# Moving seventeen depthwise-convolution taps from VectorE to TensorE in a one-core hybrid decoder step

## Chip, core and metric

One core of one Trainium2 chip runs the whole program in one launch. The metric is the device time of that core in microseconds (us). PE is TensorE, DVE VectorE, ACT ScalarE, POOL GpSimd and SP the engine whose queue issues most transfers.

## What is computed

Two layers of a decoder trunk for a prompt of 512 positions and 8 x 4 sampled positions (544 rows in all, 1024 channels). The change lies in layer 0, whose mixer has two branches that are joined by an output projection:

```
proj = h @ w_in
a_in, q, k, v, fg = split(proj)              # 2*512, 512, 512, 512, 8 columns
glu  = val * sigmoid(gate)
conv = depthwise_conv(concat(hist, glu), conv_w)     # 31 taps, 512 channels
y    = silu(layer_norm(conv + conv_b))
s    = q @ k^T * scale + f_q - f_k, causal           # 8 heads of 64
att  = softmax(s) @ v                                # prompt: 512 x 512 per head
x    = x + concat(y, att) @ w_out
```

The 32 sampled rows attend to cached pages of keys and values as well. Behind the mixer come a squared-ReLU MLP, a second layer (a chunked spatial-gating mixer) and a second MLP.

## The kernel before

It is written by hand for the five engines: each engine has one program in a fixed order, and semaphores (`wait_ge`, `then_inc`) are all that ties them together. An engine that waits holds up everything behind it in its own program.

Layer 0 goes through these stages. PE projects the GLU columns (8 tiles) and then queries, keys and values in 30 steps `m` (6 column blocks of 5 row tiles). Then come the prompt's attention **items**: 32 of them, `s` = 0 to 31, each one head and one block of 128 queries against the 128 to 512 keys before it. Items 0 to 9 run inside the last projection steps (table `ITEMS`); items 10 to 31 run alone, in loops `for s in range(FIRST_ALONE, ...)` that PE, ACT and DVE each have. After them PE turns the cached key pages (`turn_pages`) for the sampled rows, and then does the output projection.

For one item the work goes round three engines:

- PE `scores(s)` (L957 and the mask product L959), two or three items ahead of the rest of the slot
- DVE `maximum(s)` (L2015), ACT `exponent(s)` (L1491), DVE `share(s)` (a reciprocal L2021 and the multiply L2023)
- PE `turn_probs(s)` (transposes L969), ACT `copy_probs(s)` (L1501), and for each second item PE `values(t)` (L987)

Each head pair ends with `pair_hi` (ACT L1506) and `pair_lo` (DVE L2028). Scores alternate between PSUM banks 2 and 3 up to item 13; from item 14 on bank 6 is one of three. Bank 6 holds the cumulated forget values until DVE `forget_rows` (L2037, L2041) has read them in the slot of item 10, so `scores(14)` has `pe.wait_ge(smp_ok, 1)`.

The convolution runs on DVE in 124 steps (4 channel blocks `c` of 31 taps), one `scalar_tensor_tensor` of 128 x 512 each (L1932), strewn over the program by hand: `CONV_GLU` and `CONV_NAT` say how many follow each GLU tile and each projection step (`CONV_NAT` ends in 5, 4: five after step 28, four after step 29), and `CONV_ATT = 1` puts one into each lone slot until all are done. Two interleaved `lanes` keep neighbouring steps on different channel blocks.

The LayerNorm of the convolution needs sums over channels, which PE makes with a matrix of ones (`channel_sums`, L1004): the mean after item `LN_MEAN` = 25, the variance after item `LN_VAR` = 30. DVE `centre` (L2049) and ACT `conv_square` (L1519) stand two and three slots behind the mean. ACT loads the square root's table behind item 30 (L1569) and takes the root (L1571) behind the last item.

POOL stores the values (L737, L739) when all are projected, and then clears the room for the sampled queries (`q_all`, L743), which ACT `sample_prep` fills from item 12 on. SP fetches cached pages: keys 0 to 2 early, values 0 to 3 behind `prep_done` and the scores, keys 3 and later behind the last of these (L552).

Of the kernel before, what the change touches and what calls it, by code (L numbers as in the profile page):

```python
# [32 lines left out]
CONV_GLU = (0, 0, 4, 5, 6, 5, 6, 2)  # L33
CONV_NAT = (3, 2, 4, 0, 4, 0, 3, 3, 2, 4,
            3, 2, 0, 2, 3, 0, 2, 3, 2, 3,
            4, 3, 3, 3, 5, 4, 5, 4, 5, 4)
CONV_ATT = 1
CONV_LEAD = 10
SAMPLED_AT = {3: 0, 5: 1, 12: 2, 15: 3}
ITEMS = {3: (0,), 4: (1, 2), 5: (3,), 6: (4, 5), 7: (6,), 8: (7, 8), 9: (9,)}  # L40
FIRST_ALONE = 10
LN_MEAN, LN_VAR = 25, 30

SGU_VAR = 3

P = 128
# [38 lines left out]
def build(nc, i, o):  # L85
# [78 lines left out]
    with ExitStack() as ctx:  # L164
# [108 lines left out]
        nf_T = at("nf_T", [H * NB, KS], F32, zone_nb + 1024)  # L273
        kn_T = at("kn_T", [P, PAIRS, NS], F32, zone_nb + 2176)
        assert 2688 <= 3 * 4 * 4 * (HD + 2) and 2 * TB <= 5120
        kc_T = [at(f"kc_T{s}", [P, PAIRS, NEWC], F32, reg2 + (4096 * s + 5120 if s < 3 else 2 * KT * TB - 6144))
                for s in range(4)]
        K_SLOTS = (zone_t, zone_t + 4096, zone_gs, zone_glu, zone_glu + 4096)
# [44 lines left out]

        ps = ctx.enter_context(nc.psum_tensor("ps", [P, 8, 512], F32))

        V_STEPS = CT * TAPS
        PAGE_BANK = ((3, 4), (2, 5))
        MIX_BANK, MIX_BANK_S = (2, 4, 5), (3, 6, 7)
        OUT_PAIR = (1, 0, 3, 1, 0, 1, 0, 1)
# [117 lines left out]
        rn_sqrt = sem("rn_sqrt")  # L447
        logT_ok, log_T, fg_done, z_ok, ln_ok, logf_ok = sem("logT_ok"), sem("log_T"), sem("fg_done"), sem("z_ok"), sem("ln_ok"), sem("logf_ok")
        fc_done, fc_ok = sem("fc_done"), sem("fc_ok")
        sig_done, glu_done, conv_done = sem("sig_done"), sem("glu_done"), sem("conv_done")  # L450
        glu_nT, glu_nat_ok = sem("glu_nT"), sem("glu_nat_ok")
        s_done, max_done, exp_done, p_ready, pT_done, pT_evac = (sem("s_done"), sem("max_done"), sem("exp_done"),
# [185 lines left out]
        def _(pool):  # L638
# [92 lines left out]
            for m in range(4 * TT):  # L731
                forget_columns(m)
                if m - 1 >= 2 * TT:
                    store_keys(m - 1)
            store_keys(4 * TT - 1)
            pool.wait_ge(v_evac, 2 * TT)
            pool.dma_start(o["v_prompt"][0, 0].rearrange("(t p) h d -> p t (h d)", p=P),  # L737
                           v_nat[:, 1:TT, :]).then_inc(v_stored, 16)
            pool.dma_start(o["v_sample"][0].rearrange("b q h d -> (b q) (h d)"), v_nat[0:NS, 0, :]).then_inc(v_stored, 16)  # L739

            pool.wait_ge(nat_done, 6 * TT)
            pool.wait_ge(s_done, 2 * QT)
            pool.memset(q_all[:, :, NS:T], 0.0).then_inc(bd_zero, 1)  # L743

            pool.wait_ge(ml_done, 1)
            pool.wait_ge(tile_done, ordinal(N_OUT))
# [47 lines left out]
        def _(pe):  # L794
# [228 lines left out]
            for m in range(6 * TT):  # L1023
# [28 lines left out]
                for s in ITEMS.get(m - 4 * TT, ()):  # L1052
                    item_slot(s)

            for s in range(FIRST_ALONE, n_items):
                item_slot(s)
                if s == LN_MEAN:
                    pe.wait_ge(conv_done, V_STEPS)
                    pe.wait_ge(psum_red, CT)
                    pe.wait_ge(v_evac, 2 * TT)  # L1060
                    channel_sums(c_f, mean_done)
                if s == LN_VAR:
                    pe.wait_ge(squared, CT)
                    channel_sums(cs_f, var_done)
# [298 lines left out]
        def _(act):  # L1363
# [191 lines left out]
            for n in range(N_OUT - 2, N_OUT):  # L1555
                split_hi(n % 4, n + 4)

            for s in range(FIRST_ALONE, H * QT):
                item_slot(s)
                if 12 <= s < 12 + H:  # L1560
                    if s == 12:
                        act.wait_ge(bd_zero, 1)
                        act.wait_ge(smp_ok, 1)
                    sample_prep(s - 12)
                if s in (LN_MEAN + 3, LN_MEAN + 4):
                    conv_square(2 * (s - LN_MEAN - 3))
                    conv_square(2 * (s - LN_MEAN - 3) + 1)
                if s == H * QT - 2:
                    act.activation(soft[:, 3, 0:1], eps[:, 0:1], ACT.Sqrt)  # L1569
# [264 lines left out]
        def _(dve):  # L1834
# [77 lines left out]
                dve.tensor_tensor(gate[:, 3, :], gate[:, 3, :], gate[:, 2, :], ALU.subtract).then_inc(logT_ok, 1)  # L1912


            lanes = [(c, tap) for c in (0, 2) for tap in range(TAPS)], [(c, tap) for c in (1, 3) for tap in range(TAPS)]
            turn = lanes[0][:CONV_LEAD] + [u for pair in zip(lanes[1], lanes[0][CONV_LEAD:]) for u in pair]
            turn += lanes[1][len(lanes[0]) - CONV_LEAD:]
            place = {u: at_ for at_, u in enumerate(turn)}
            assert len(turn) == V_STEPS

            def conv(steps):

                for u in range(next_step[0], min(next_step[0] + steps, V_STEPS)):
# [147 lines left out]
            for m in range(6 * TT):  # L2071
# [18 lines left out]
                    sampled_taps(SAMPLED_AT[m])  # L2090
                conv(CONV_NAT[m])

            for s in range(FIRST_ALONE, H * QT):
                item_slot(s)
                if s == FIRST_ALONE:
                    forget_rows()
                conv(CONV_ATT)
                if s in (LN_MEAN + 2, LN_MEAN + 3):
                    centre(2 * (s - LN_MEAN - 2))
                    centre(2 * (s - LN_MEAN - 2) + 1)  # L2100
            assert next_step[0] >= V_STEPS
            for n in range(N_OUT, N_OUT + 3):
                split_lo(n, n)
            dve.wait_ge(root_done, 1)
# [382 lines left out]
```

## Time and profile before

| what | value |
|---|---|
| time, median of 3 runs | 1243.57 us (1240.55 to 1243.95) |
| the profiled execution: its time, its span | 1243.86 us, 1242.2 us |
| mean granted clock of PE in it | 0.989 |
| PE busy | 1199.2 us (97%) |
| weight loads busy | 1160.6 us (93%) |
| DVE busy | 855.9 us (69%) |
| ACT busy | 605.3 us (49%) |
| POOL busy | 64.9 us (5%) |

The span is the time from the first to the last instruction; the rest of the device time lies around it. A busy PE is not PE at its peak, since matmuls are pipelined and a slower clock also shows as busy. Shares are averages over all stages; the stage of the lone items takes only some 55 us of the 1242.

### The profile page before, as it was taken

What the parts mean: (1) busy time and instruction counts of PE and PEld (TensorE: products, weight loads), DVE (VectorE), ACT (ScalarE), POOL (GpSimd) and SP (SyncE); (2) the same over time, 40 slices, a digit from 0 to 9 for tenths busy, and PEclk for the clock granted to TensorE, in tenths of its full rate; (3) what the DMA queues carried; (4) which work ended last, traced back from release to release, by engine and by line L of the source; (5) the groups of instructions that cost most, each with busy time, mean ns of one, the idle gap of its engine ahead of it and who ended that gap; (6) DMA issues with size and microseconds to landing.
All of it is one profiled execution on the core that took longest, in us unless ns stands there. A gap on an engine that the chain in (4) does not pass through costs nothing.

```text
span 1242.2 us, 23180 instructions
## 1 busy us (share of the span) xinstructions
PE 1199.2 (97%) x9394; PEld 1160.6 (93%) x9394; DVE 855.9 (69%) x1416; ACT 605.3 (49%) x1176; POOL 64.9 (5%) x111
## 2 busy tenths in 40 slices
PE   6999998999899999999999999989999999999998
PEld 5999886679899999999999999989999999999998
DVE  5798888766985684684686635668965855856852
ACT  5726654654564273373373424535752642642641
POOL 4010300000000000000000021030000000000000
PEclk9999998999999999999999999999999999999999
DMA  5322231253133143143132122222251241341412
GB/s 161 105 84 72 68 122 37 87 169 136 35 123 116 34 150 104 43 148 102 55 116 69 58 91 91 69 74 68 68 167 38 76 163 35 106 133 35 134 37 73
DMA packets 111777, 113.41 MB, mean 91 GB/s; under 512 B 6430, under 2 KB 105898, under 8 KB 111663
## 3 DMA queue, kind: packets, MB, share of 16 engines
q1 hardware_dynamic: 110111, 107.50, 26.8%
q0 software_dynamic: 1472, 4.41, 1.1%
q8 instruction: 75, 1.23, 0.4%
q14 instruction: 31, 0.25, 0.1%
q10 hardware_dynamic: 88, 0.02, 0.0%
HBM read 107.18 MB, written 5.16 MB: 90 GB/s over the span
## 4 chain that ended last, share of the span: by engine, by line
PE 85%; DVE 8%; ACT 3%; issue 1%; DMA 1%; POOL 1%; SPq 0%; ACTq 0%; DVEq 0%
PE ps L1270 31%; PE ps L1246 26%; PE ps L805 15%; PE ps L1044 5%; PE ps L957 1%; DMA w_raw<-in_w_in_ab 1%; PE ps L1165 1%; DVE w_lo L1843 1%; PE ps L987 1%; DVE c_f L1932 1%; DVE w_lo L2223 1%; PE ps L1004 1%; PE ps L969 1%; POOL A_lo L779 1%; DVE a_f L2460 1%
## 5 line engine op out<-in xcount | busy, mean ns | idle before, releaser
L1636 ACT ACTIVATE w_hi<-w_raw 128x512 fp32r<-128x512 f32 x320 | 197.5, 626 | 234.5 <-PE ps L1270 177.6
L2223 DVE TENSOR_TENSOR w_lo<-w_raw,w_hi 128x512 fp32r<-128x512 f32 x320 | 215.0, 686 | 11.9 <-ACT w_hi L1636 11.8
L1270 PE MATMUL ps<-A_hi,w_hi 128*128 128x272 f32 x1024 | 212.2, 288 | 0.0
L1270 PE MATMUL ps<-A_lo,w_hi 128*128 128x272 f32 x1024 | 212.0, 288 | 0.0
L1270 PE MATMUL ps<-A_hi,w_lo 128*128 128x272 f32 x1024 | 211.2, 288 | 0.0
L1270 PEld LDWEIGHTS ps<-A_hi,w_hi 128*128 128x128 f32 x1024 | 160.9, 188 | 0.1
L2382 DVE TENSOR_TENSOR t_f<-ps,r_all 128x544 f32<-128x544 f32 x64 | 46.4, 724 | 166.2 <-PE ps L1270 166.2
L1270 PEld LDWEIGHTS ps<-A_hi,w_lo 128*128 128x128 f32 x1024 | 160.9, 188 | 0.0
L1270 PEld LDWEIGHTS ps<-A_lo,w_hi 128*128 128x128 f32 x1024 | 159.9, 189 | 0.0
L1246 PE MATMUL ps<-B_lo,w_hi 128*128 128x272 f32 x512 | 147.7, 288 | 0.0
L1246 PE MATMUL ps<-B_hi,w_lo 128*128 128x272 f32 x512 | 147.6, 288 | 0.0
L1246 PE MATMUL ps<-B_hi,w_hi 128*128 128x272 f32 x512 | 147.4, 288 | 0.0
L1246 PE MATMUL ps<-t_h,w_hi 128*128 128x272 f32 x384 | 112.3, 293 | 5.8 <-DVE w_lo L2223 5.8
L1246 PE MATMUL ps<-t_l,w_hi 128*128 128x272 f32 x384 | 111.9, 291 | 0.0
L1246 PE MATMUL ps<-t_h,w_lo 128*128 128x272 f32 x384 | 111.3, 290 | 0.0
L1246 PEld LDWEIGHTS ps<-B_hi,w_lo 128*128 128x128 f32 x512 | 96.4, 188 | 0.0
L1246 PEld LDWEIGHTS ps<-B_hi,w_hi 128*128 128x128 f32 x512 | 96.4, 188 | 0.0
L1246 PEld LDWEIGHTS ps<-B_lo,w_hi 128*128 128x128 f32 x512 | 96.3, 188 | 0.0
L1932 DVE SCALAR_TENSOR_TENSOR c_f<-glu_p,conv_wT,c_f 128x512 f32<-128x512 f32 x120 | 83.4, 743 | 0.2
L805 PE MATMUL ps<-A_hi,w_hi 128*128 128x272 f32 x352 | 75.4, 296 | 8.2 <-DVE xT L1875 4.3
L1246 PEld LDWEIGHTS ps<-t_h,w_hi 128*128 128x128 f32 x384 | 73.0, 190 | 6.3 <-DVE w_lo L2223 6.2
L805 PE MATMUL ps<-A_lo,w_hi 128*128 128x272 f32 x352 | 74.1, 292 | 0.0
(337 smaller groups left out, 2446.6 us busy)
## 6 DMA issues: line engine op xcount, KB each, us to landing
w_raw<-in_w_ff_up SPq DMA_DIRECT2D x64, 512.0 KB, 4.7
w_raw<-in_w_ff_down SPq DMA_DIRECT2D x64, 512.0 KB, 5.2
w_raw<-in_w_in_ab SPq DMA_DIRECT2D x20, 512.0 KB, 4.7
w_raw<-in_w_in_c SPq DMA_DIRECT2D x16, 512.0 KB, 4.5
w_raw<-in_w_out_ab SPq DMA_DIRECT2D x8, 512.0 KB, 4.8
k_pg<-in_cache_k SPq DMA_DIRECT2D x16, 256.0 KB, 4.2
v_pg<-in_cache_v SPq DMA_DIRECT2D x16, 256.0 KB, 3.3
w_raw<-in_w_out_c SPq DMA_DIRECT2D x8, 512.0 KB, 4.4
```

The costliest lines, as they stand in the source:

```text
L779: pool.tensor_tensor(A_lo[:, k, :], a_f[:, k % 2, :], A_hi[:, k, :].bitcast(F32), ALU.subtract)\
L805: mm = pe.matmul(ps[:, 2 * s + half, 0:HALF], wt[:, j % 4, k, :], mv[:, k, half * HALF:(half + 1) * HALF], start=(k == 0 and at_ == 0), st ...
L957: pe.matmul(ps[:, bank, 0:n], qT[0:HD + 2, h, NS + P * q:NS + P * q + P], kT[0:HD + 2, h, NS:NS + n], start=True, stop=False, skip_group_c ...
L969: mm = pe.transpose(ps[:, 4 + s % 2, P * j:P * j + P], prob[:, s % 3, P * j:P * j + P], ident[:, :])
L987: mm = pe.matmul(ps[HD * even:HD * even + HD, 7, P * q:P * q + P], v_nat[:, 1 + j, HD * h:HD * h + HD], pT[(2 * t + even) % 6][:, P * j:P ...
L1044: mm = pe.matmul(nat_ps(m), mv[:, k, c0:c0 + P], wt[:, s:s + 2, k, :], start=(k == 0 and at_ == 0), stop=(k == KT - 1 and at_ == 2))
L1246: mm = pe.matmul(ps[:, product_bank((name, u)), 0:HALF], wt[:, k, :], mv[:, k, :], start=(name in ("p1", "p2", "p5") and k == 0 and at_ == 0),
L1270: mm = pe.matmul(down_banks(u)[:, half, :], wt[:, k % KH, :], mv[:, k, half * HALF:(half + 1) * HALF], start=(k == 0 and at_ == 0), stop=( ...
L1636: act.activation(ring(w_hi, q), half_source(q), ACT.Copy).then_inc(fh_done, 1)
L1932: dve.scalar_tensor_tensor(out=c_f[:, c, NS:T], in0=glu_p[:, c, tap:tap + S], scalar=conv_wT[:, c, tap:tap + 1], in1=c_f[:, c, NS:T], op0= ...
L2223: dve.tensor_tensor(ring(w_lo, q), half_source(q), ring(w_hi, q).bitcast(F32), ALU.subtract)\
L2382: dve.tensor_tensor(two(t1_f[:, 1, :]), down_banks(j), two(r_all[:, :]), ALU.mult).then_inc(dn_evac, 1)
```

## The change

- The last 8 taps of channel block 2 and the last 9 of block 3 leave DVE. For each, ACT makes a diagonal matrix of the tap's 128 weights (`tap_diagonal`: the identity, scaled by the weights), two in each lone slot from item 10 on; PE multiplies the shifted GLU rows by it (`tap_product`), two in each lone slot from item 11 on, and adds the products up in PSUM banks 0 and 1. DVE adds each bank to its channel block once, behind items 16 and 20 (`add_taps`).
- The DVE steps left are 107. `CONV_NAT` ends in 3, 0 where it had 5, 4, and no convolution step remains among the lone items, where there were 11.
- `LN_MEAN`, `LN_VAR` go from 25, 30 to 22, 27; `centre` and `conv_square` go with them.
- On POOL the clearing of `q_all` moves ahead of the two stores of the values, and waits for the first eight scores only.

The diagonals lie where the projection's input was (first half of `A_hi`), which is free until the LayerNorm's result is written there.

```diff
-            3, 2, 0, 2, 3, 0, 2, 3, 2, 3,
-            4, 3, 3, 3, 5, 4, 5, 4, 5, 4)
-CONV_ATT = 1
+            4, 3, 3, 3, 5, 4, 5, 4, 3, 0)
+PE_TAPS = 17
+ADD_AT = {16: 2, 20: 3}
-LN_MEAN, LN_VAR = 25, 30
+LN_MEAN, LN_VAR = 22, 27
...
-        V_STEPS = CT * TAPS
+        V_STEPS = CT * TAPS - PE_TAPS + 2
+        pe_taps = ([(2, tap) for tap in range(TAPS - PE_TAPS // 2, TAPS)] +
+                   [(3, tap) for tap in range(TAPS - (PE_TAPS + 1) // 2, TAPS)])
...
             store_keys(4 * TT - 1)
+            pool.wait_ge(s_done, 2 * QT)
+            pool.memset(q_all[:, :, NS:T], 0.0).then_inc(bd_zero, 1)
             pool.wait_ge(v_evac, 2 * TT)
...
-            pool.wait_ge(nat_done, 6 * TT)
-            pool.wait_ge(s_done, 2 * QT)
-            pool.memset(q_all[:, :, NS:T], 0.0).then_inc(bd_zero, 1)
...
+            def tap_product(u):
+                c, tap = pe_taps[u]
+                pe.wait_ge(diag_ok, u + 1)
...
+                last = u + 1 == PE_TAPS or pe_taps[u + 1][0] != c
+                mm = pe.matmul(ps[:, c - 2, :], diag[:, u, :], glu_p[:, c, tap:tap + S],
+                               start=(u == 0 or pe_taps[u - 1][0] != c), stop=last)
+                if last:
+                    mm.then_inc(taps_done, 1)
...
             for s in range(FIRST_ALONE, n_items):
                 item_slot(s)
+                for u in range(2 * (s - FIRST_ALONE - 1), min(PE_TAPS, 2 * (s - FIRST_ALONE))):
+                    if s > FIRST_ALONE:
+                        tap_product(u)
...
+            def tap_diagonal(u):
+                c, tap = pe_taps[u]
+                if u == 0:
+                    act.wait_ge(nat_done, 6 * TT)
+                    act.wait_ge(vec_ok, 2)
+                act.activation(diag[:, u, :], ident[:, :], ACT.Copy, scale=conv_wT[:, c, tap:tap + 1]).then_inc(diag_ok, 1)
...
+                for u in range(2 * (s - FIRST_ALONE), min(PE_TAPS, 2 * (s - FIRST_ALONE) + 2)):
+                    tap_diagonal(u)
...
+            def add_taps(c):
+                dve.wait_ge(taps_done, c - 1)
+                dve.wait_ge(conv_done, V_STEPS - 2)
+                dve.tensor_tensor(c_f[:, c, NS:T], ps[:, c - 2, :], c_f[:, c, NS:T], ALU.add).then_inc(conv_done, 1)
...
-                conv(CONV_ATT)
+                if s in ADD_AT:
+                    add_taps(ADD_AT[s])
```

PE's program at the lone items 11 and 12, before (a row is an instruction or a run of equal ones: line, operation, output <- inputs):

```order
L957 MATMUL ps<-kT,qT 128x384
L959 MATMUL ps<-mask_b,ident_b 128x128
L957 MATMUL ps<-kT,qT 128x512
L959 MATMUL ps<-mask_b,ident_b 128x128
L969 MATMUL ps<-ident,prob 128x128 x2
L957 MATMUL ps<-kT,qT 128x512
L959 MATMUL ps<-mask_b,ident_b 128x128
L969 MATMUL ps<-ident,prob 128x128 x3
```

The same place after the change:

```order
L962 MATMUL ps<-kT,qT 128x384
L964 MATMUL ps<-mask_b,ident_b 128x128
L962 MATMUL ps<-kT,qT 128x512
L964 MATMUL ps<-mask_b,ident_b 128x128
L974 MATMUL ps<-ident,prob 128x128 x2
L1068 MATMUL ps<-glu_p,diag 128x512 x2
L962 MATMUL ps<-kT,qT 128x512
L964 MATMUL ps<-mask_b,ident_b 128x128
L974 MATMUL ps<-ident,prob 128x128 x3
```

Two tap products of 512 columns stand behind the transposes of item 11, and so on through item 18, with one behind item 19; the scores of the next item come after them.

PE's program where the variance is summed, before (items 29 and 30, then the transposes of item 31):

```order
L969 MATMUL ps<-ident,prob 128x128 x7
L987 MATMUL ps<-pT_109,v_nat 64x128
L987 MATMUL ps<-pT_110,v_nat 64x128
...
L1004 MATMUL ps<-cs_f,ones 128x272 x8
L969 MATMUL ps<-ident,prob 128x128 x4
```

After the change (items 27 and 28, around the scores of items 30 and 31):

```order
L962 MATMUL ps<-kT,qT 128x512
L964 MATMUL ps<-mask_b,ident_b 128x128
L974 MATMUL ps<-ident,prob 128x128 x2
L1009 MATMUL ps<-cs_f,ones 128x272 x8
L962 MATMUL ps<-kT,qT 128x512
L964 MATMUL ps<-mask_b,ident_b 128x128
L974 MATMUL ps<-ident,prob 128x128 x3
```

The variance sums stand ahead of the last scores, where they stood behind item 30's values and ahead of the last transposes.

## Rows read from the trace of the kernel before

**Rows 1.** The page's chain that ended last, shares of the span by engine.

```profile
PE 85%; DVE 8%; ACT 3%; issue 1%; DMA 1%; POOL 1%; SPq 0%; ACTq 0%; DVEq 0%
```

**Rows 2.** Windows: length, then busy PE, PEld, DVE, ACT, POOL, clock, DMA, GB/s.

```profile
200.00:205.00 5.00, 2.75 (x12) 1.22 (x12) 4.92 (x8) 3.39 (x9) 2.19 (x3) 1.00 0.61 223
205.00:207.30 2.30, 0.00 (x0) 0.00 (x0) 2.27 (x8) 0.67 (x2) 0.00 (x0) 0.56 0.00 0
207.30:222.30 15.00, 14.99 (x67) 10.15 (x69) 10.70 (x28) 7.95 (x30) 0.00 (x0) 0.50 0.00 1
222.30:235.00 12.70, 11.38 (x93) 7.39 (x89) 10.87 (x30) 8.98 (x32) 0.00 (x0) 1.00 0.35 126
```

**Rows 3.** Timeline of PE: the start of scores 14 (start, length, instruction, wait).

```profile
207.31 2.08 PE L957 MATMUL ps<-kT,qT 66*128 66x512 f32 x2 [2.89 <-DVE self_q L2041]
```

**Rows 4.** Timeline of DVE from step 29 to `forget_rows`.

```profile
200.35 1.99 DVE L2023 TENSOR_SCALAR prob<-prob,soft 128x256 f32<-128x256 f32 x1
...
202.86 2.72 DVE L1932 SCALAR_TENSOR_TENSOR c_f<-glu_p,conv_wT,c_f 128x512 f32<-128x512 f32 x4
...
205.97 0.15 DVE L2021 RECIPROCAL soft<-soft 128x1 f32<-128x1 f32 x1
206.15 0.35 DVE L2023 TENSOR_SCALAR prob<-prob,soft 128x256 f32<-128x256 f32 x1
...
206.79 0.47 DVE L2041 TENSOR_TENSOR self_q<-ps,sel 64x128 f32<-64x128 f32 x2
```

**Rows 5.** Timeline of POOL: the first store of the values and the clearing.

```profile
199.96 0.75 POOL L737 DMA_DIRECT2D out_v_prompt<-v_nat  x1 [38.52 <-ACT v_nat L1450]
...
201.22 0.97 POOL L743 MEMSET q_all<- 128x1024 f32 x1
```

**Rows 6.** Timeline of ACT: the weight splits, exponent 11's end, the table load.

```profile
200.64 2.02 ACT L1369 ACTIVATE w_hi<-w_raw 128x1024 fp32r<-128x1024 f32 x2
...
202.89 0.23 ACT L1491 ACTIVATION_READ_ACCUMULATOR prob<-ps,soft 128x1 f32 x1
...
248.26 1.28 ACT L1569 ACT_TABLE_LOAD   x1
```

**Rows 7.** Timeline of PE at full clock: scores 27 to the mean sums.

```profile
233.05 0.60 PE L957 MATMUL ps<-kT,qT 66*128 66x256 f32 x2
233.49 0.22 PE L959 MATMUL ps<-mask_b,ident_b 128*128 128x128 bf16 x1
...
233.90 1.09 PE L987 MATMUL ps<-pT,v_nat 128*64 128x128 f32 x16
234.93 0.91 PE L957 MATMUL ps<-kT,qT 66*128 66x384 f32 x2
235.68 0.22 PE L959 MATMUL ps<-mask_b,ident_b 128*128 128x128 bf16 x1
235.74 0.28 PE L969 MATMUL ps<-ident,prob 128*128 128x128 f32 x1
235.85 3.83 PE L1004 MATMUL ps<-c_f,ones 128*128 128x272 f32 x16
239.52 0.81 PE L957 MATMUL ps<-kT,qT 66*128 66x384 f32 x2
```

**Rows 8.** Timeline of PE: its waits from item 29 to the second page turn.

```profile
245.86 0.66 PE L969 MATMUL ps<-ident,prob 128*128 128x128 f32 x4 [1.22 <-DVE prob L2023]
...
247.81 3.93 PE L1004 MATMUL ps<-cs_f,ones 128*128 128x272 f32 x16 [0.48 <-ACT cs_f L1519]
...
252.86 1.09 PE L987 MATMUL ps<-pT,v_nat 128*64 128x128 f32 x16 [0.69 <-ACT pT L1501]
...
255.54 1.06 PE L1079 MATMUL ps<-ident,k_pg 128*128 128x128 f32 x8 [0.56 <-DVE A_lo L2028]
```

**Rows 9.** Timeline of SP's queue: key pages 3 and later.

```profile
244.34 17.09 SPq L552 DMA_DIRECT2D k_pg<-in_cache_k  x10
```

**Rows 10.** Windows of PE alone, at the start of the first MLP: busy PE, clock, DMA.

```profile
342.00:344.00 2.00, 2.00 (x11) 0.50 0.47 137
```

More of the change, by code:

```diff
@@ L275, in build @@
         assert 2688 <= 3 * 4 * 4 * (HD + 2) and 2 * TB <= 5120
+        diag = at("diag", [P, PE_TAPS, P], F32, reg1)
+        assert 4 * P * PE_TAPS <= CT * TB
         kc_T = [at(f"kc_T{s}", [P, PAIRS, NEWC], F32, reg2 + (4096 * s + 5120 if s < 3 else 2 * KT * TB - 6144))
@@ L449, in build @@
         fc_done, fc_ok = sem("fc_done"), sem("fc_ok")
+        diag_ok, taps_done = sem("diag_ok"), sem("taps_done")
         sig_done, glu_done, conv_done = sem("sig_done"), sem("glu_done"), sem("conv_done")
@@ L1053, in _ @@
                     item_slot(s)
+            def tap_product(u):
+                c, tap = pe_taps[u]
+                pe.wait_ge(diag_ok, u + 1)
+                if u == 0:
+                    pe.wait_ge(v_evac, 2 * TT)
+                    pe.wait_ge(glu_done, CT)
+                last = u + 1 == PE_TAPS or pe_taps[u + 1][0] != c
[3 more added lines that the diff above has]
+                    mm.then_inc(taps_done, 1)
             for s in range(FIRST_ALONE, n_items):
                 item_slot(s)
+                for u in range(2 * (s - FIRST_ALONE - 1), min(PE_TAPS, 2 * (s - FIRST_ALONE))):
+                    if s > FIRST_ALONE:
+                        tap_product(u)
                 if s == LN_MEAN:
@@ L1556, in _ @@
                 split_hi(n % 4, n + 4)
+            def tap_diagonal(u):
+                c, tap = pe_taps[u]
+                if u == 0:
+                    act.wait_ge(nat_done, 6 * TT)
+                    act.wait_ge(vec_ok, 2)
+                act.activation(diag[:, u, :], ident[:, :], ACT.Copy, scale=conv_wT[:, c, tap:tap + 1]).then_inc(diag_ok, 1)
             for s in range(FIRST_ALONE, H * QT):
                 item_slot(s)
+                for u in range(2 * (s - FIRST_ALONE), min(PE_TAPS, 2 * (s - FIRST_ALONE) + 2)):
+                    tap_diagonal(u)
                 if 12 <= s < 12 + H:
@@ L1912, in log_forget @@
                 dve.tensor_tensor(gate[:, 3, :], gate[:, 3, :], gate[:, 2, :], ALU.subtract).then_inc(logT_ok, 1)
-            lanes = [(c, tap) for c in (0, 2) for tap in range(TAPS)], [(c, tap) for c in (1, 3) for tap in range(TAPS)]
+            lanes = [[(c, tap) for c in pair for tap in range(TAPS) if (c, tap) not in pe_taps] for pair in ((0, 2), (1, 3))]
             turn = lanes[0][:CONV_LEAD] + [u for pair in zip(lanes[1], lanes[0][CONV_LEAD:]) for u in pair]
@@ L1918, in _ @@
             place = {u: at_ for at_, u in enumerate(turn)}
-            assert len(turn) == V_STEPS
+            assert len(turn) == V_STEPS - 2 == sum(CONV_GLU) + sum(CONV_NAT), (len(turn), sum(CONV_GLU) + sum(CONV_NAT))
             def conv(steps):
-                for u in range(next_step[0], min(next_step[0] + steps, V_STEPS)):
+                for u in range(next_step[0], next_step[0] + steps):
                     c, tap = turn[u]
@@ L2100, in _ @@
                     centre(2 * (s - LN_MEAN - 2) + 1)
-            assert next_step[0] >= V_STEPS
+            assert next_step[0] == V_STEPS - 2
             for n in range(N_OUT, N_OUT + 3):
```

## Prediction

> **What bounds the kernel now.** I read the chain of waits first: 85% of the span is PE [rows 1], so time is won or lost where PE waits or works more. The change touches only the lone attention items, about 199 to 255.5 us of the span, so I then went through that stretch: windows for busy time and granted clock, then the timelines of the five engines. Nothing behind the stretch changes: the second page turn starts at 255.54 [rows 8], and what follows hangs on that through semaphores. The prediction is therefore the shift of that one start.
>
> The reader should see four things in the stretch.
>
> - From 200 to 207.3 PE does little (2.75 us busy of 5, then none of 2.3) [rows 2]. Its longest wait ends at 207.31 with scores 14, released by DVE's `self_q` [rows 3]. DVE was late there for two reasons: `share(10)` took 1.99 us from 200.35 where the same operation takes 0.35, and four convolution steps (2.72 us) came before the maximum of item 12 [rows 4].
> - After that idle time the granted clock of PE goes to the lower level, 1.2 GHz: 0.56 in the window of 205 to 207.3, 0.50 from 207.3 to 222.3, then 1.00 again [rows 2]. PE is busy 14.99 of 15.00 us in the slow window. Its work there takes twice its time.
> - At full clock PE is the fullest engine of the stretch, but not full: 11.38 of 12.70 us busy, DVE 10.87, ACT 8.98 [rows 2].
> - The tail (items 28 to 31) has waits of 1.22, 0.48, 0.69 and 0.56 us on PE [rows 8].
>
> So the change puts work on the engine with the least room. It has to be paid out of the idle time before scores 14, the slow clock behind it, and the small waits.
>
> **The change part by part.**
>
> *Scores 14 start sooner.* The four convolution steps after step 29 are gone, so DVE reaches the maximum of item 12 at once and then waits for exponent 11. ACT cannot give that sooner: the two weight splits (2.02 us from 200.64) stand before it, and it ends at 202.89 + 0.23 = 203.12 [rows 6]. From the reciprocal of `share(11)` to the start of scores 14 it took 207.31 - 205.97 = 1.34 us [rows 3, 4], so scores 14 start at 204.5, **2.8 us sooner**. It cannot be much sooner, because of ACT; at worst nothing is won.
>
> *The clearing of `q_all`.* POOL had idled 38.52 us when the values were ready, and the 0.97 us clearing came behind the stores [rows 5]. `share(10)` ran from 200.35 to 202.34, just past the end of the clearing at 202.19 [rows 4, 5]: the two block each other. Moved, the clearing runs as soon as eight scores are made, inside the projection, where one DVE operation may be late by up to 1 us while PE works through its projection. I cost it at zero, and its gain too, since exponent 11 ends only at 203.12 and `share(11)` hangs on that. If that cover is gone, the cost is at most its own 0.97 us. `sample_prep` waits for it much later (item 12). The Trainium skill (SBUF — State Buffer, "Who interferes with whom") says that the port pair shared by GpSimd and VectorE is an exclusive lock for a whole instruction, and that writing the descriptors of a GpSimd DMA needs it as well. By that rule the stores left behind still hold `share(10)` for part of its time, and the move would bring less than the 1.64 us that the row shows as lost; by rule and by row the sum stays as it is.
>
> *The work of items 14 to 27 on PE* (scores 14 to scores 28) without waits and at full clock. Prices are start-to-start distances [rows 7]: a score product 233.49 - 233.05 = 0.44 for 256 columns, so 0.22 per 128; a mask 235.74 - 235.68 = 0.06; a transpose 235.85 - 235.74 = 0.11; sixteen value products 234.93 - 233.90 = 1.03, so 0.064 each; scores behind a value block take 0.09 more (235.68 - 234.93 = 0.75 for 384 columns against 0.66). The fourteen items have 34 score blocks of 128 columns (7.5), 7 times 0.09 (0.6), 14 masks (0.8), 37 transposes (4.1) and 76 value products (4.9): 17.9 us.
>
> *The taps.* No tap product is in the old trace. The nearest row is the channel sums: the same full 128 x 128 weights in f32, eight products of 272 columns in 239.52 - 235.85 = 3.67 us [rows 7], 1.687 ns a column, so 0.864 us for 512 columns and **14.7 us for 17**. From below: by the same row at least this much at full clock, since the columns are counted; a tap that falls into a wait is free, but I already count items 14 to 27 without waits. From above: 0.97 us each (score price 0.88 plus 0.09), 16.5 in all, and twice as much at the lower clock.
>
> *Mean sums.* They now come after item 22, so before scores 28: 3.67 us here, and 3.67 less in the tail.
>
> Scores 28 then start at 204.5 + 17.9 + 14.7 + 3.7 = 240.8 against 234.93 [rows 7]: 5.9 later, with 3.67 of the tail already done, so **+2.2**. If PE still waits in this part as it did at full clock (12.70 - 11.38 = 1.3 in 12.7 us [rows 2]), up to 2 more.
>
> *DVE and ACT.* DVE loses 17 steps and gains two adds of the size of `pair_lo`; both adds come one or two items after their bank is complete, so they wait for nothing and only free DVE. ACT gains 17 copies of 128 columns, about 0.2 to 0.3 us each, some 4 us spread over nine slots that become longer by 1.7 us each: hidden. A product waits for its diagonal, but the diagonal is made a slot earlier.
>
> *The tail.* It took 255.54 - 234.93 = 20.6 us, 16.9 without the mean sums. The variance sums now come before scores 31, so they no longer cover ACT's table load of 1.28 us [rows 6], which stands between the last probability copies: +1.3. Against that, part of the 1.22 us wait for `share` [rows 8] now lies under the sums: about -0.6. Together **+0.6**; bounds -2.9 (all four waits gone) and +2.
>
> *SP's queue.* Keys 3 and later follow the last scores [rows 9]; these come nearer to their use by some 5 us, but the pages are needed only at the fourth page turn, which is later than 255.54 too. I cost it at nothing.
>
> **Sum.** +2.2 + 0.6 = +2.8 us on the profiled execution's 1243.86, which is 0.3 above the median of the runs. I forecast 1246.4 for the median: 0.23% slower, less than the 0.3% (3.7 us) that a measurement of this kernel can tell from no change. The forecast's own range is 1242.5 to 1249.5, from the bounds above.
>
> **Rivals.**
>
> *The clock falls again (slower).* PE is still thin from 200 to 204.5: scores 12 and 13, two short blocks, and three waits. In the old trace the fall came after the same start plus 2.9 us of idle [rows 2, 3]. Rows for: a fall can come at a fixed moment whatever PE does next; elsewhere in the trace the first products of the MLP run at 0.50 though dense [rows 10]. Against: the longest idle is gone, and the clock stayed at 1.00 throughout 200 to 205. Decision point: whether PE's work between 200 and 204.5 is thin enough. Price: a slow stretch as long as before (15 us) costs half of that, 7.5; one of 2 to 4 us, as in dense work, 1 to 2. The tap products are dense, so I take 6 to 8 us as the usual slow stretch: 3 to 4 more, 1250. The Trainium skill (TensorE: Matmul & The Clock Gate, "What's actually happening") says that throttled is the default and activity releases it; by that rule the taps would shorten a slow stretch, and the old one of 15 us would not come back.
>
> *Scores 14 gain nothing (the change doesn't do what it says).* If `forget_rows` is held up by something else, the 2.8 us stay lost and the idle time still brings the slow clock: 1249 or more.
>
> *The taps hide better (faster or same).* If all four waits of the tail vanish (-2.9) instead of +0.6, the sum is -0.7: 1243. To be faster by 3.7 us, PE would have to fill nearly all its waits and the slow stretch would have to be dearer in other runs than in this one. The spread of the runs (3.4 us) allows a little of that.
>
> **How the numbers follow.** Forecast 0.60, of it 0.46 within 3.7 us and 0.14 above; clock falls 0.19 (slower); scores 14 gain nothing 0.07 (slower); taps hide better 0.14, of it 0.06 within and 0.08 faster. Faster 0.08, same 0.52, slower 0.40. The range goes from 1241 (part of the faster case is left out) to 1252 (the longest slow stretch is left out).
>
> **What would show it.** Right: scores 14 at about 204.5; the granted clock at 1.00 from 200 to 256; tap products 0.86 us apart; PE without waits from item 11 to item 22; scores 28 near 241; a wait of over 1 us before the last value block, released by ACT; the second page turn near 258.3. Wrong: a window at 0.50 behind 205; products at another price; a second page turn at or before 255.5.

## The result, and the profile after

| what | before | after |
|---|---|---|
| time, median | 1242.91 us (1240.55 to 1243.95, 5 runs) | 1249.16 us (1247.07 to 1249.81, 5 runs) |
| ratio to before, 95% interval | | 1.005 (1.0035 to 1.0065) |
| the profiled execution: time, span | 1243.86 us, 1242.2 us | 1247.07 us, 1245.4 us |
| mean granted clock of PE | 0.989 | 0.995 |

The change makes the kernel slower by 6.25 us, 0.5%. The forecast was 1246.4 and slower by 0.23%. The time lies inside the range, but the likeliest case (within 0.3%) is not what came: the slower rival came, nearly to its price of 1250.

The page of the changed kernel, busy times and the chain by engine (compare [rows 1]): PE is busy 7.7 us longer than before, DVE 11.3 us shorter. DVE's share of the chain is one point lower, in both traces of the change; PE's is one higher in this one alone.

```profile
PE 1206.9 (97%) x9428; PEld 1161.1 (93%) x9428; DVE 844.6 (68%) x1401; ACT 609.4 (49%) x1193; POOL 64.9 (5%) x111
...
PE 86%; DVE 7%; ACT 3%; issue 1%; DMA 1%; POOL 1%; SPq 0%; ACTq 0%; DVEq 0%
```

Windows of the changed kernel from the end of the last projection step to scores 28: length, then busy PE, PEld, DVE, ACT, POOL, clock, DMA, GB/s (as in [rows 2]).

```profile
197.30:202.30 5.00, 3.22 (x18) 1.65 (x16) 3.00 (x9) 4.80 (x13) 1.27 (x2) 1.00 0.56 206
202.30:209.10 6.80, 6.43 (x12) 2.87 (x11) 2.60 (x9) 2.84 (x9) 0.00 (x0) 0.50 0.04 12
209.10:224.10 15.00, 15.00 (x85) 8.69 (x84) 4.97 (x16) 9.23 (x35) 0.00 (x0) 1.00 0.00 1
224.10:243.20 19.10, 19.02 (x112) 12.12 (x110) 8.69 (x27) 9.83 (x34) 0.00 (x0) 1.00 0.28 84
```

The first row is thin for PE (3.22 us of 5). At 202.3 the clock falls to half for 6.8 us. Behind that PE is full: 15.00 of 15.00 and 19.02 of 19.10 us, while DVE works 4.97 of 15. PE now bounds the stretch alone, and DVE waits for it.

PE's timeline after the change (start, length, instruction, wait): scores 14, two taps at half clock, two at full clock, scores 28, and the waits of the tail (compare [rows 3, 7, 8]).

```profile
202.82 2.07 PE L962 MATMUL ps<-kT,qT 66*128 66x512 f32 x2 [0.37 <-DVE self_q L2072]
...
205.22 3.62 PE L1068 MATMUL ps<-glu_p,diag 128*128 128x512 f32 x4
208.63 1.28 PE L962 MATMUL ps<-kT,qT 66*128 66x512 f32 x2
...
213.26 1.88 PE L1068 MATMUL ps<-glu_p,diag 128*128 128x512 f32 x4
214.98 0.38 PE L962 MATMUL ps<-kT,qT 66*128 66x128 f32 x2
...
243.23 0.91 PE L962 MATMUL ps<-kT,qT 66*128 66x384 f32 x2
...
246.13 0.44 PE L992 MATMUL ps<-pT,v_nat 128*64 128x128 f32 x4 [0.88 <-DVE A_lo L2059]
...
248.19 3.93 PE L1009 MATMUL ps<-cs_f,ones 128*128 128x272 f32 x16 [0.28 <-ACT cs_f L1540]
...
257.76 1.09 PE L992 MATMUL ps<-pT,v_nat 128*64 128x128 f32 x16 [1.27 <-ACT pT L1522]
...
260.48 1.06 PE L1100 MATMUL ps<-ident,k_pg 128*128 128x128 f32 x8 [0.60 <-DVE A_lo L2059]
```

The wait of 2.89 us before scores 14 has become 0.37 us. Two taps take 208.63 - 205.22 = 3.41 us at half clock and 214.98 - 213.26 = 1.72 us at full clock. The second page turn starts at 260.48 where it started at 255.54.

The stretch starts at a different moment in every execution, so from here on **the stage** is the distance from the end of the last projection step (198.99 before, 197.30 after) to the second page turn: 56.55 us before, 63.18 us after, **6.63 longer**. All traces of this study:

| kernel | start | stage | of it at half clock | span behind the second page turn |
|---|---|---|---|---|
| before | 198.99 | 56.55 | 17.1 | 986.7 |
| before, second trace | 199.43 | 53.70 | 13.6 | 986.5 |
| before + 23 fillers | 198.63 | 53.61 | 6.8 | 985.0 |
| before + 30 fillers | 197.96 | 51.18 | none | 987.3 |
| the change | 197.30 | 63.18 | 6.8 | 984.9 |
| the change, second trace | 198.61 | 63.35 | 6.8 | 985.0 |
| the change + 11 fillers | 198.12 | 60.08 | none | 987.9 |
| the same, sums at 25 and 30 | 198.86 | 59.78 | none | 986.6 |
| the same, clearing late | 197.38 | 62.80 | 3.4 | 985.0 |
| the change without taps | 199.31 | 51.12 | 10.2 | 985.0 |
| the change without taps + 11 fillers | 200.01 | 46.81 | none | 986.6 |
| vector late | 197.53 | 54.64 | 10.2 + 3.4 | 987.4 |
| vector late + 11 fillers | 199.06 | 51.29 | 6.8 | 987.8 |
| vector late + 21 fillers | 197.66 | 49.60 | none | 984.9 |

The four columns of numbers are in us, one trace each. A filler is a product of the identity with the matrix of ones into a free PSUM bank, which nobody reads; it only keeps PE at work where it would wait. "Vector late" is explained below.

### The profile page after: what moved, and what is told of

It is laid out like the page before. It is cut to its first block, busy times and chain, and to the rows that moved or that the text cites. A ratio compares the mean times of both kernels' runs of the same rounds, so it can differ in the third digit from the quotient of the medians.

```text
span 1245.4 us, 23253 instructions
## 1 busy us (share of the span) xinstructions
PE 1206.9 (97%) x9428; PEld 1161.1 (93%) x9428; DVE 844.6 (68%) x1401; ACT 609.4 (49%) x1193; POOL 64.9 (5%) x111
## 4 chain that ended last, share of the span: by engine, by line
PE 86%; DVE 7%; ACT 3%; issue 1%; DMA 1%; POOL 1%; SPq 0%; ACTq 0%; DVEq 0%
PE ps L1291 31%; PE ps L1267 26%; PE ps L810 15%; PE ps L1049 5%; PE ps L1068 1%; PE ps L962 1%; DVE w_lo L1874 1%; DMA w_raw<-in_w_in_ab 1%; PE ps L1186 1%; DVE w_lo L2261 1%; PE ps L992 1%; PE ps L1009 1%; ACT w_hi L1390 1%; POOL A_lo L784 1%; DVE a_f L2498 1%
## 5 line engine op out<-in xcount | busy, mean ns | idle before, releaser
L1291 PE MATMUL ps<-A_hi,w_lo 128*128 128x272 f32 x1024 | 211.2, 288 | 0.0
L810 PE MATMUL ps<-A_hi,w_lo 128*128 128x272 f32 x352 | 73.2, 289 | 0.0
```

The costliest lines, as they stand in the source:

```text
L810: mm = pe.matmul(ps[:, 2 * s + half, 0:HALF], wt[:, j % 4, k, :], mv[:, k, half * HALF:(half + 1) * HALF], start=(k == 0 and at_ == 0), st ...
L1291: mm = pe.matmul(down_banks(u)[:, half, :], wt[:, k % KH, :], mv[:, k, half * HALF:(half + 1) * HALF], start=(k == 0 and at_ == 0), stop=( ...
```

## The experiments

The first batch asks whether the clock or the work made the loss, and what the taps cost. Its runs of before have a median of 1241.07 us (23 runs).

**The change with its clock held.** The change with eleven fillers around items 10 and 11: `fill(2)` ahead of scores 12 and behind them, `fill(1)` behind item 10's transposes, `fill(4)` ahead of scores 13 and `fill(2)` behind them. The definition, without the calls:

```diff
+            def fill(n):
+                pe.wait_ge(v_evac, 2 * TT - 1)
+                for _ in range(n):
+                    pe.matmul(ps[:, 0, 0:P], ident[:, :], ones[:, :], start=True, stop=True)
```

> The changed kernel, with 11 small f32 products of ones (128 columns, 0.21 us each at full clock) put into a free PSUM bank where PE waits around items 10 and 11, ahead of the first tap. Theory A (two costs: 2.8 us of PE work beyond the idle time it fills, and 3.8 us because the granted clock falls at about 203 us): the clock stays at 1.00 from 200 to 256 us, the distance from scores 14 to the second page turn falls from 57.7 to about 53.8 us, and the time is 3 us above the kernel before, about 1246. Rival B (the loss is PE work alone, the clock's fall is only a sign of it): the clock may stay up, but the distance stays at 57 us or more and the time at 1249.

Windows of this kernel, PE alone (length, busy PE, clock, DMA, GB/s), first the whole stage, then two places far behind it:

```profile
198.10:258.20 60.10, 56.97 (x340) 1.00 0.21 72
340.00:350.00 10.00, 6.07 (x27) 0.66 0.45 146
824.00:832.00 8.00, 5.96 (x33) 0.79 0.47 147
```

The same two places in the change:

```profile
340.00:350.00 10.00, 5.91 (x38) 0.83 0.21 64
824.00:832.00 8.00, 5.83 (x44) 1.00 0.45 147
```

The clock stays at 1.00 through the stage, which takes 60.08 us (54.49 from scores 14, where theory A had 53.8): the fall costs the change **3.10 us**. What is left, 60.08 - 56.55 = **+3.53**, is the figure that answers to the forecast of +2.8. But the whole time did not follow: 1247.62 us (1245.67 to 1250.64, 6 runs), ratio 1.0056 (1.0041 to 1.007). In this execution the clock fell for longer at the start of the first MLP and once more near 826, and the rest of the span took 987.9 instead of 984.9 us. So it gave 3.0 back elsewhere. That the one brings the other about is not shown: two more kernels of the table with these eleven fillers have 986.6 and 985.0 us there.

**Before with its clock held** by 23 such products around items 10 and 11.

> The kernel before, with 23 such products in its waits between items 10 and 11 (14 of them in the 2.9 us ahead of scores 14). Theory A: the stretch of 15 us at half clock goes, scores 14 start where they did, the second page turn comes 5.7 us after scores 14 sooner than before (48.2 us becomes 42.5), and the time is about 1237. Rival B: the clock's stretch is worth little, since DVE and ACT set the pace of the items: less than 1.5 us, 1241.5 or more.

The fall was put off, not avoided. Windows of PE, and its wait ahead of item 18's values:

```profile
216.00:220.00 4.00, 2.50 (x18) 1.00 0.00 0
220.00:230.00 10.00, 10.00 (x55) 0.66 0.46 159
...
219.67 0.44 PE L987 MATMUL ps<-pT,v_nat 128*64 128x128 f32 x4 [1.50 <-DVE A_lo L2042]
```

Half clock came at about 221.5, behind an idle time of 1.50 us in which PE waited for `pair_lo` of the pair before (`A_lo`). The stage took 53.61 us (45.17 from scores 14), between theory A (42.5) and rival B (less than 1.5 us won; it was 3.1). The whole: 1240.08 us (1238.92 to 1244.35, 10 runs), ratio 1.0001 (0.999 to 1.0013).

**Vector late + 11 fillers.** This keeps all 124 steps on DVE and takes only the other thought of the change: no convolution steps in the way of item 12's maximum.

```diff
-            4, 3, 3, 3, 5, 4, 5, 4, 5, 4)
+            4, 3, 3, 3, 5, 4, 5, 4, 5, 0)
-LN_MEAN, LN_VAR = 25, 30
+LN_MEAN, LN_VAR = 26, 31
...
-                conv(CONV_ATT)
+                if s > FIRST_ALONE:
+                    conv(CONV_ATT)
```

The clearing on POOL stands ahead of the stores, as in the change.

> The kernel before, all 31 taps on DVE, but with the four steps behind projection step 29 moved into the lone slots (one in each slot from item 11 to 25), the mean and variance sums behind items 26 and 31, the clearing sooner as in the change, and 11 filling products around items 10 and 11. Theory A: scores 14 start 2.8 us sooner as in the change, the clock stays at 1.00, DVE has room for 15 steps of 0.67 us among the lone items, and the second page turn comes 7 us sooner than before: about 1236. Rival C (DVE is the limit of the lone items, so that taking 17 steps from it was needed): the items slow down by the steps, and the time is 1240 or more.

Stage 51.29 us (45.70 from scores 14), 5.26 shorter than before where theory A had 7; scores 14 at +5.59 as in the change. Again the clock fell behind a wait for `A_lo` (1.49 us before 217.27). The whole: 1239.89 us (1237.66 to 1242.95, 12 runs), ratio 0.9993 (0.9981 to 1.0004), no difference that the measurement can tell.

**The change without taps + 11 fillers.** Diagonals, products and additions are left out, and with them the last 8 and 9 taps of two channel blocks.

```diff
-                    if s > FIRST_ALONE:
-                        tap_product(u)
+                    pass
...
-                    tap_diagonal(u)
+                    pass
...
-                if s in ADD_AT:
-                    add_taps(ADD_AT[s])
```

> The changed kernel without the 17 diagonals, products and the two adds (the last 8 and 9 taps of two channel blocks are left out of the convolution), with the 11 filling products. Theory A: the distance from scores 14 to the second page turn is 53.8 us less 13.4, about 40.4 us, so a tap costs 0.79 us of its 0.86 and hardly any hides; time about 1232.5. Rival D (the taps hide in PE's waits, the loss comes from the moved sums): the distance shrinks by less than 7 us.

Stage 46.81 us (41.22 from scores 14), whole 1234.7 us (2 runs), ratio 0.995 (0.9931 to 0.9968). Against the change with its clock held the taps cost 60.08 - 46.81 = **13.27 us**, 0.78 for each of the 17. They have 0.86 of PE time each, so nine tenths of it stands on the path.

The second batch (before there: 1244.75 us, one run) asks how constant the traces are, and tries the two smaller parts of the change.

**Before, a second trace.**

> The kernel before, unchanged, for a second trace. All distances run from the end of the last projection to the second page turn; it was 56.55 us in the first trace (17.1 us at half clock inside). Theory: executions of one kernel differ mainly in how long the clock stays down in this stage, so at a mean granted clock of 0.988 to 0.991 the distance is 55 to 57 and at 0.994 it is 52 to 54. Rival: the stage is the same 56.5 (0.3 either way) in every execution, and the clock differs elsewhere.

Windows of PE in it (length, busy PE, clock, DMA, GB/s):

```profile
199.40:202.60 3.20, 1.76 (x9) 1.00 0.29 111
202.60:216.20 13.60, 11.51 (x40) 0.50 0.16 57
```

PE's timeline in it, its wait at the fall, scores 14 and the second page turn:

```profile
202.83 0.69 PE L969 MATMUL ps<-ident,prob 128*128 128x128 f32 x2 [1.25 <-DVE prob L2023]
...
207.75 2.08 PE L957 MATMUL ps<-kT,qT 66*128 66x512 f32 x2 [1.86 <-DVE self_q L2041]
...
253.13 1.06 PE L1079 MATMUL ps<-ident,k_pg 128*128 128x128 f32 x8 [0.56 <-DVE A_lo L2028]
```

Half clock lasted 13.6 us, and the stage took 53.70 us, **2.85 less** than in the trace that the prediction read, at a mean clock of 0.991 (the whole: 1241.43 us). Neither side had the number quite: the stage does differ between executions, but at 0.991 it was already below the 55 that the theory gave. The row shows something more useful: the clock fell at 202.6, in a wait of 1.25 us, and PE then worked from 202.83 until 207.75 - 1.86 = 205.9. **It fell before the long wait for `self_q` began.**

**The change, a second trace.**

> The changed kernel, unchanged, for a second trace. Theory: the fall of the clock behind scores 12 and 13 belongs to the kernel, so half clock for about 6.8 us from about 203 is there again and the distance from the end of the last projection to the second page turn is 63.2 (0.4 either way). Rival: the fall was a matter of that one execution; clock 1.00 through the stage and 60.1, as with the filler products.

```profile
198.60:203.90 5.30, 3.38 (x18) 1.00 0.57 209
203.90:210.70 6.80, 6.57 (x10) 0.50 0.00 1
```

These windows of PE show the same fall for the same 6.8 us, and the stage took 63.35 us (1248.71 us the whole). The fall belongs to the kernel.

**Sums at 25 and 30**, in the change with fillers.

```diff
-LN_MEAN, LN_VAR = 22, 27
+LN_MEAN, LN_VAR = 25, 30
```

> The change with the filler products (clock held at 1.00) and the LayerNorm sums back at items 25 and 30. Theory: moving the sums forward earned nothing: it uncovered the table load (1.28 us) and hid no more than half a microsecond elsewhere, so the distance to the second page turn is 59.3 (58.8 to 59.8) where the same kernel with sums at 22 and 27 took 60.08. Rival: the earlier sums shorten the tail, so undoing them lengthens it: 61 or more.

59.78 us (the whole 1246.92, one run), inside what the theory gave: the earlier sums do not pay. That they cost 0.30 us is one trace against one; two traces of the change itself differ by 0.17.

**Clearing late**, in the change with fillers: back behind the stores.

```diff
-            pool.wait_ge(s_done, 2 * QT)
-            pool.memset(q_all[:, :, NS:T], 0.0).then_inc(bd_zero, 1)
             pool.wait_ge(v_evac, 2 * TT)
...
+            pool.wait_ge(nat_done, 6 * TT)
+            pool.wait_ge(s_done, 2 * QT)
+            pool.memset(q_all[:, :, NS:T], 0.0).then_inc(bd_zero, 1)
```

> The change with the filler products and the clearing of the queries' room back behind the stores of the values. Theory: the share of item 10 again takes about 2 us, but exponent 11 ends later than that, so scores 14 start as before at 5.6 us behind the last projection and the second page turn comes at 60.1 (0.2 either way). Rival: the 1.6 us of the late share reach scores 14, at 6.5 or more, and the second page turn comes at 61 or more.

62.80 us (the whole 1246.87, one run), scores 14 at +6.66: by the time the rival. The rows say how. DVE's timeline in it, `share(10)` and the end of `forget_rows`, and POOL's clearing:

```profile
198.74 1.99 DVE L2069 TENSOR_SCALAR prob<-prob,soft 128x256 f32<-128x256 f32 x1
...
202.53 0.47 DVE L2087 TENSOR_TENSOR self_q<-ps,sel 64x128 f32<-64x128 f32 x2
...
199.61 0.97 POOL L749 MEMSET q_all<- 128x1024 f32 x1
```

The same operation of DVE with the clearing early:

```profile
203.12 0.47 DVE L2086 TENSOR_TENSOR self_q<-ps,sel 64x128 f32<-64x128 f32 x2
```

`share(10)` takes 1.99 us again, but `self_q`, for which scores 14 wait, starts at 202.53 - 197.38 = +5.15 against 203.12 - 198.12 = +5.00: 0.15 late. The other 0.9 came from the experiment itself. Late probabilities of item 10 held up PE (a wait of 0.75 us before 200.79), and the fillers queued behind it then had to be worked through before scores 14. The remaining 1.7 came later, where the clock fell for 3.4 us at 246.5: PE's variance sums, here and with the clearing early.

```profile
246.20 5.62 PE L1010 MATMUL ps<-cs_f,ones 128*128 128x272 f32 x16 [0.28 <-ACT cs_f L1555]
```

```profile
245.90 3.93 PE L1009 MATMUL ps<-cs_f,ones 128*128 128x272 f32 x16 [0.28 <-ACT cs_f L1554]
```

So the run does not measure the clearing in the kernel without fillers; the row of `self_q` bounds it at about 0.15 us.

The third batch (before: 1241.12 us, 17 runs) holds the clock through the whole stage.

**Vector late + 21 fillers**, and **before + 30 fillers**: seven more fillers in the wait ahead of item 18's values, and in the first kernel three ahead of item 26's.

```diff
                 turn_probs(s)
...
+                if s == 18:
+                    fill(7)
+                if s == 26:
+                    fill(3)
                 if s % 2 == 0 and s >= 2:
                     values(s // 2 - 1)
```

> No taps on TensorE. The kernel before with the convolution steps behind the last projection step taken out and done one per item from item 11 on, the sums at 26 and 31, the clearing sooner, 11 filler products around items 10 and 11, and new: 7 fillers in the wait ahead of item 18's value block and 3 ahead of item 26's. Theory: the clock fell at 219 in the last version because PE stood 1.5 us there; filled, it stays at 1.00 through the stage, the half-clock 6.8 us cost half of that, and the distance from the end of the last projection to the second page turn is 48.0 (47.5 to 49) instead of 51.29; the whole time is 1236.5 to 1238.5, ratio about 0.997. Rival: the fall comes a little later or lasts longer in the MLP behind, so that the stage gains and the whole does not: 1239 to 1241.

> The kernel before with 23 filler products around items 10 and 11 and 7 more in the wait ahead of item 18's value block; nothing else changed. Theory: with the clock held at 1.00 through the whole stage the second page turn comes at 50.3 (49.8 to 51.3), so that the change with its clock held (60.08) stands 9 to 10 us behind a kernel before that keeps its clock: the profile of before hid that, since half its stage ran at half clock. Rival: the old order is bound by VectorE and not by the clock there, and stays at 53 or more.

Windows of PE in the first of them, the stage and the start of the first MLP (length, busy PE, clock, DMA, GB/s):

```profile
197.70:247.30 49.60, 45.39 (x327) 1.00 0.26 87
330.00:344.00 14.00, 10.95 (x74) 0.88 0.46 152
```

and the stage in the second:

```profile
198.00:249.10 51.10, 47.21 (x344) 1.00 0.24 85
```

The clock stays up in both stages. The first has 1237.8 us (1233.9 to 1239.1, 12 runs), ratio **0.9974** (0.9959 to 0.9988): faster than before and than the change. Its trace is of the fastest of the 12. Seven of them take 1237.4 us or more at a mean clock of 0.993 or 0.994, against 0.995 to 0.998 in the others, and no trace shows where the clock is down in those. Its stage was expected at 48.0 and took 49.60: the 6.8 us at half clock had cost 1.7 and not 3.4. At full clock PE waits for DVE again:

```profile
221.08 0.66 PE L968 MATMUL ps<-ident,prob 128*128 128x128 f32 x4 [0.49 <-DVE prob L2040]
...
228.92 0.44 PE L986 MATMUL ps<-pT,v_nat 128*64 128x128 f32 x4 [0.83 <-DVE A_lo L2045]
```

The second wait stands behind the three new fillers, which take another 0.6 us; with 11 fillers PE waited 0.76 us there, for ACT. Together the time without useful work grew by 1.2 us; the rest of the difference is not followed.

The second kernel's stage took 51.18, inside its range (the whole 1238.13, one run). It is the fair base for the change: with the clock up in both, the change stands 60.08 - 51.18 = **8.9 us** behind.

**The change without taps**, without fillers.

> The change without the diagonals, the tap products and the two additions (the last 8 and 9 taps of two channel blocks are left out), and without fillers. Theory: the fall behind scores 12 comes without taps as well, at 202 to 205, and lasts as in the kernel before (13.6 to 17.1 us at half clock) because the dense tap products that ended it after 6.8 us are missing; second page turn at 50 to 54. Rival: the taps have no part in how long it lasts, 6.8 us again and 48.5 to 50.

Stage 51.12 us (the whole 1237.09, one run) with 10.2 us at half clock, from 206.1 and so later than expected. The length lies between the two expectations: longer than the 6.8 with taps, shorter than the 13.6 and 17.1 of before, where PE also stood idle within the slow stretch.

**Vector late without fillers.** Before in this batch: 1241.54 us (17 runs).

> The version that keeps all taps on VectorE (steps behind the last projection step one per item from item 11 on, sums at 26 and 31, clearing sooner), this time without any filler product. Theory: the better order alone is worth little because the clock falls at 202 to 205 and stays down for 10 to 17 us, which costs 4 to 5; second page turn at 52.5 to 54.5 against 49.60 with fillers, whole time 1239.5 to 1241.5, ratio 0.998 to 1.000. Rival: the fillers only move the clock's loss to a later place, so that the whole time is that of the filled version, 1237 to 1238.5 and a ratio of 0.997, whatever the stage shows.

```profile
197.50:252.20 54.70, 47.21 (x285) 0.88 0.23 79
330.00:344.00 14.00, 9.90 (x61) 0.76 0.32 99
814.00:826.00 12.00, 8.74 (x54) 0.86 0.29 98
```

These windows of PE (stage, first MLP, a place in the second layer) show the clock down in all three. The stage took 54.64 us; the whole 1242.36 us (1240.49 to 1242.9, 12 runs), ratio 1.0005 (0.9992 to 1.0019): the theory's side, each number a little above its range. The intervals of the two versions do not overlap, so the fillers are worth some 4 us in the whole time here, and the better order alone nothing that can be told.

## Why the prediction was wrong on the likeliest case and right on most of its parts

**Scores 14, 2.8 us sooner: right.** They start at +5.52 in both traces of the change, where 204.5 - 198.99 = 5.51 was forecast. The reason held too. DVE's timeline in the change:

```profile
198.66 0.45 DVE L2054 TENSOR_SCALAR prob<-prob,soft 128x256 f32<-128x256 f32 x1
...
201.46 0.16 DVE L2052 RECIPROCAL soft<-soft 128x1 f32<-128x1 f32 x1 [1.19 <-ACT prob L1512]
...
210.01 0.69 DVE L2046 TENSOR_REDUCE soft<-ps 128x1 f32<-128x512 f32 x1 [3.23 <-PE ps L964]
```

and ACT's, the end of exponent 11 and the table load of the tail:

```profile
201.20 0.23 ACT L1512 ACTIVATION_READ_ACCUMULATOR prob<-ps,soft 128x1 f32 x1
...
255.72 1.28 ACT L1600 ACT_TABLE_LOAD   x1
```

DVE is idle 1.19 us for exponent 11, which ends at 201.43: ACT sets that start, as the prediction said.

**The clearing of `q_all`: cost and gain near zero, right.** POOL's timeline in the change:

```profile
183.87 0.96 POOL L743 MEMSET q_all<- 128x1024 f32 x1 [24.13 <-PE ps L964]
198.27 0.75 POOL L745 DMA_DIRECT2D out_v_prompt<-v_nat  x1 [13.45 <-ACT v_nat L1471]
199.01 0.53 POOL L747 DMA_DIRECT2D out_v_sample<-v_nat  x1
```

`share(10)` (198.66 to 199.11) now runs beside the two stores and takes 0.45 us where it took 1.99 [rows 4]. In all nine traces with the clearing early it takes 0.45 or 0.46, in all five with the clearing late 1.99. How the clearing holds it is less plain than the prediction's "block each other": by the rows of before the clearing starts at 201.22, when 0.45 us from 200.35 would have been over. The prediction had weighed the Trainium skill (SBUF — State Buffer, "Who interferes with whom"), by which a store's descriptors need the same port pair as the clearing. The measurement decides: beside these stores the operation took 0.10 us longer than the 0.35 elsewhere, so the move won 1.54 of the 1.64 us.

**The clock stays at 1.00: wrong.** This is the step that failed, and the main one. Its argument was "the longest idle is gone". In the second trace of before this idle was not the cause: the clock fell ahead of it. The prediction's own rows did not bear it out either. It has the fall behind 2.9 us of idle; but the idle began at 207.31 - 2.89 = 204.42 [rows 3], and a mean of 0.56 from 205.00 to 207.30 [rows 2] puts the fall at about 205.3, 0.9 us into it. What stands ahead of these falls is the thin stretch behind the projection: PE busy 1.76 of 3.20 and 3.22 of 5.00 us in the windows above, and 2.75 of 5.00 in three short pieces with waits between them in the trace that was read [rows 2]. The change left that stretch as it was; filled with eleven products, it no longer brought the fall. The price given for this rival, 3 to 4 us, was right: 3.10 by the run with the clock held. It rests on a slow stretch of 6 to 8 us, which no row of the trace read has (it has 17.1 us here and 3.4 near 342); that 6.8 came is a lucky guess. The Trainium skill (TensorE: Matmul & The Clock Gate, "What's actually happening") says that activity releases the throttle; the lengths agree as far as they go, 6.8 us with taps and 10.2 without them (in vector late too, with another 3.4 later).

**The work on PE: +2.8 forecast, +3.53 measured with the clock up.** The taps were priced at 0.864 us and took 0.86. From scores 14 to scores 28 the sum had 17.9 + 14.7 + 3.7 = 36.3; with the clock held it was 240.94 - 203.71 = 37.23, without a wait in it. The prediction's "up to 2" more was for waits, so the 0.9 is a term priced too low: the transposes and value products took 10.1 us where the sum has 4.1 + 4.9. PE's timeline in the change with 11 fillers, at item 18:

```profile
225.58 0.39 PE L974 MATMUL ps<-ident,prob 128*128 128x128 f32 x2
225.90 0.44 PE L992 MATMUL ps<-pT,v_nat 128*64 128x128 f32 x4
226.27 1.98 PE L1082 MATMUL ps<-glu_p,diag 128*128 128x512 f32 x4
```

Two transposes ahead of a value block take 225.90 - 225.58 = 0.32 us and not 0.22, and four value products 0.37 and not 0.26; the prediction had priced a lone transpose and a block of sixteen. The tail was forecast at 17.5 (its terms 16.9, 1.3 and -0.6 make 17.6) and took 260.48 - 243.23 = 17.25: the table load stands uncovered with 1.27 us as forecast, and a new wait of 0.88 us for `A_lo` came ahead of item 26's values. Taking the sums back gave 0.30. ACT's diagonals, priced at 0.2 to 0.3 us, took 0.34 each and stayed hidden.

**The base of the sum: wrong by what the clock did in one execution.** The prediction took the stage of one trace, 56.55 us, and called it near the median. Its mean clock of 0.989 is near the low end of the 23 executions of before in the first batch (0.988 to 0.994): another execution of the same kernel takes 53.70, and with the clock up the old stage is 51.18. The forecast +2.8 therefore counted as a gain that 15 us of slow clock go away, and this gain is not the change's: empty products bring it to the old stage as well. Put together from the two traces of each kernel, the stage grew by 63.27 - 55.13 = 8.14 us; the span behind it was 1.59 us shorter (984.98 against 986.57), and the start 1.26 us earlier. That gives +5.3 for the spans, beside +6.25 for the medians; that the whole came so near to the slower rival's 1250 is in part chance. The start varies from 197.30 to 200.01 over all kernels here and by 1.31 between the two traces of the change, so that part can be chance. The 1.6 us go with a half-clock stretch near 825 that both traces of before have and both of the change have not; whether that comes from the change or by chance stays open with two traces each.

The runs without a trace say the same of the clock. In the three large batches of before, 19 of 57 executions have a mean clock of 0.994, and these take 1237.1 to 1239.1 us. The five of the change have 0.994 or 0.995 and take 1247.1 to 1249.8. At the same mean clock the change is some 10 us behind, and not 6.

**Why the taps cannot pay here.** With the clock up, the stage takes 51.18 us in the old order and 46.81 in the change without its taps: what DVE sheds, with the other moves, is worth 4.4 us. The taps then cost 13.3. After the change DVE is idle for 3.23 us in one slot (the row at 210.01, right behind the slow stretch), while PE has no wait left to fill. In the old order PE was busy 47.21 of 51.10 us, but thirty fillers are part of that. The seven ahead of item 18's values, two records each:

```profile
217.35 1.73 PE L1014 MATMUL ps<-ones,ident 128*128 128x128 f32 x14
```

Seven take up to 1.73 us, so the thirty make 6 to 7 us. The room for real work was about 10 us, spread over many waits, and the taps bring 14.7.

## What to carry to other kernels

Before moving work to the fuller engine, compare the two engines at the same clock: a stretch at half clock makes PE look slow, and its end looks like a gain of whatever change is being priced. One trace shows one execution; where the clock falls and for how long differs between executions, so read two before taking a stage as the base. Thin work in front of a dense stage is worth filling, with real work or with empty products in the waits, but what counts is the whole time, since the clock may fall later instead.

## What the runs showed of the hardware that was not expected

- The clock fell without a long idle: in the second trace of before at 202.6, where PE had been busy 1.76 of the 3.20 us ahead and its longest wait was 1.25 us; filling such waits kept it at 1.00 in the change.
- Kept up in one stage, it could stay down longer in another: the change with fillers won 3.1 us in the stage and lost 3.0 behind it. In the trace of vector late + 21 fillers this did not happen (984.9 us behind the stage); that version was faster, but most of its other executions have a lower mean clock than the traced one.
- Over fourteen traces the span behind the second page turn comes in three groups: 984.9 to 985.0 us (six traces), 986.5 to 986.7 (four) and 987.3 to 987.9 (four). In the kernels whose rows are shown, it goes with how long the clock was down near 340 and near 825.
- A multiply on DVE of 128 x 256 took 1.99 us with a clearing on POOL behind the stores, 0.45 us beside the two stores alone, and 0.35 us elsewhere.
